# Sixteen expert-row steps are placed in the second S5 stage of a hybrid decoder step

**Profiler page.** How to read it: one execution, slowest core, us unless ns; L and a number is a source line. 1 busy time by engine, 2 the same in 40 slices (tenths; PEclk the granted TensorE clock), 3 DMA queues, 4 the chain that set the end, 5 groups by cost and what they waited for, 6 DMA issues and landing times.

```text
span 4094.6 us, 50900 instructions
## 1 busy us (share of the span) xinstructions
PE 3708.1 (91%) x21387; PEld 3130.8 (76%) x21387; DVE 2512.0 (61%) x4084; ACT 293.3 (7%) x747; POOL 764.7 (19%) x627
## 2 busy tenths in 40 slices
PE   6899799999997799879995779999998998999997
PEld 4677677777786688767885668888787887888886
DVE  3319920012488985676888857666667666666765
ACT  1010010010000010001001200000000000000000
POOL 1000000000000022242332224222323222232320
PEclk9899899999998999989997889999999999999999
DMA  9564345475332269997886979999999999999995
GB/s 326 219 252 170 133 173 188 165 263 199 143 135 93 93 250 401 420 377 302 314 334 235 311 283 421 421 421 421 418 421 415 421 421 400 421 421 421 421 399 206
DMA packets 204458, 1254.15 MB, mean 306 GB/s; under 512 B 19991, under 2 KB 53263, under 8 KB 53942
## 3 DMA queue, kind: packets, MB, share of 16 engines
q1 hardware_dynamic: 84631, 611.24, 38.4%
q0 software_dynamic: 85360, 613.98, 36.8%
q10 hardware_dynamic: 34240, 25.69, 2.0%
HBM read 1224.65 MB, written 26.54 MB: 306 GB/s over the span
## 4 chain that ended last, share of the span: by engine, by line
DMA 37%; PE 36%; DVE 20%; issue 4%; POOL 1%; ACT 0%; DVEq 0%; SPq 0%; POOLq 0%; ACTq 0%
PE banks L589 25%; DMA arena<-peer_v,arena 22%; DMA arena<-peer_u,arena 12%; PE banks L883 6%; DVE arena L1266 3%; DVE arena L1256 2%; PE banks L612 2%; POOL arena L519 1%; PE banks L571 1%; DMA arena<-w_ada 1%; DVE arena L1928 1%; PE banks L912 1%; DVE arena L1554 1%; DVE arena L1925 1%; DVE arena L1564 1%
## 5 line engine op out<-in xcount | busy, mean ns | idle before, releaser
L883 PE MATMUL banks<-arena 128*128 128x256 f32 x8192 | 1800.1, 382 | 89.6 <-DVE arena L1952 64.2
L883 PEld LDWEIGHTS banks<-arena 128*128 128x128 f32 x8192 | 1567.0, 192 | 315.8 <-issue 80.6
L589 PE MATMUL banks<-arena 128*128 128x256 f32 (+1 forms) x6432 | 1524.1, 397 | 10.1 <-DMA arena<-w_out 4.8
L589 PEld LDWEIGHTS banks<-arena 128*128 128x128 f32 x6432 | 1224.9, 192 | 275.0 <-issue 12.5
L1266 DVE SCALAR_TENSOR_TENSOR arena<-arena 128x2048 f32<-128x2048 f32 x285 | 670.1, 2351 | 384.0 <-DMA arena<-peer_v,arena 381.9
L1256 DVE SCALAR_TENSOR_TENSOR arena<-arena 128x2048 f32<-128x2048 f32 x288 | 654.5, 2291 | 228.7 <-DMA arena<-peer_u,arena 223.6
L519 POOL DMA_INDIRECT arena<-peer_u,arena x288 | 417.5, 1450 | 1920.7 <-DVE arena L1256 893.8
L519 POOL DMA_INDIRECT arena<-peer_v,arena x288 | 322.0, 1118 | 817.9 <-DVE arena L1266 741.5
L571 PE MATMUL banks<-arena 128*128 128x128 f32 (+4 forms) x413 | 75.6, 318 | 88.1 <-DVEq L1237 40.6
L1147 ACT ACTIVATE arena<-banks 128x256 f32<-128x256 f32 x128 | 48.7, 383 | 1400.3 <-PE banks L883 1400.3
L571 PEld LDWEIGHTS banks<-arena 128*128 128x128 f32 (+4 forms) x413 | 52.4, 160 | 111.3 <-DVEq L1237 41.7
(11 more groups left out here) (265 smaller groups left out, 1623.6 us busy)
## 6 DMA issues: line engine op xcount, KB each, us to landing
arena<-peer_ut SPq DMA_DIRECT2D x128, 1024.0 KB, 9.2
arena<-peer_vd SPq DMA_DIRECT2D x128, 1024.0 KB, 9.1
arena<-w_ada SPq DMA_DIRECT2D x96, 1024.0 KB, 7.3
arena<-w_in SPq DMA_DIRECT2D x96, 1024.0 KB, 4.9
arena<-w_out SPq DMA_DIRECT2D x32, 1024.0 KB, 9.0
arena<-peer_wq SPq DMA_DIRECT2D x32, 1024.0 KB, 4.9
arena<-w_proj_b SPq DMA_DIRECT2D x16, 1024.0 KB, 4.9
arena<-w_proj_a SPq DMA_DIRECT2D x16, 1024.0 KB, 7.6
```

The costliest lines, as they stand in the source:

```text
L589: last = mm(out, w, src[:, b, :], start=k == 0, stop=k == len(blocks) - 1)
L883: last = mm(dense_out(m), slab16[j][:, k, :], rows[:, k, :], start=k == 0, stop=k == KD - 1)
```

**Timings so far.**

| what | value |
|---|---|
| median of 3 runs | 4095.2 us (4093.64 to 4100.22) |
| profiled execution, its own time | 4097.19 us |
| span of the profile | 4094.6 us |
| PE busy | 3708.1 us (91%) |
| DVE busy | 2512.0 us (61%) |
| POOL busy | 764.7 us (19%) |
| HBM read | 1224.65 MB, 306 GB/s over the span |
| the chain that ended last | DMA 37%, PE 36%, DVE 20%, issue 4% |

**Task.**

```python
def _s5_branch(u, h0, ...):
    ...
    ap_re, ap_im, h_re, h_im = lax.associative_scan(_cplx_combine, (a_r, a_i, bu_re, bu_im), axis=1)
    ...
def _peer(x, w_q, keys, u_tab, v_tab):
    ...                                    # top 16 of each half, then top 16 of 256: expert, gate
    def block(args):
        xc, ec, gc = args
        act = jax.nn.gelu(jnp.einsum('nd,nkd->nk', xc, u_tab[ec]).astype(jnp.float32), approximate=False)
        return jnp.einsum('nk,nkd->nd', gc * act, v_tab[ec])
```

**Patch.**

`CHUNKS * NB` is 16. One row step is run after each unit of the second S5 stage, so every later stage constant is larger by 16 and 390 steps, not 406, are left for the dense stage. Buffer 5 is taken into the round of buffers from step 16 on, not from step 3 on.

```diff
-AFTER_S5 = 0
+AFTER_S5 = CHUNKS * NB
 AFTER_POOL = AFTER_S5 + 8
 AFTER_PB = AFTER_POOL + 16
...
 for _n in range(STEPS_END + LAST_STEPS):
-    _open = [0, 1, 2] + ([3, 4] if _n >= AFTER_HOTS else []) + ([5] if _n < U_END[2] else [])
+    _open = [0, 1, 2] + ([3, 4] if _n >= AFTER_HOTS else []) + ([5] if AFTER_S5 <= _n < U_END[2] else [])
...
                         if b == 0 and c > 0:
                             outputs(uaT[p][:, :, L * c - L:L * c], L)
+                        if p == 1:
+                            steps(NB * c + b + 1)
```

**Effect.** The kernel needs nearly the same time, 0.2% less.

The changed kernel took 4088.44 us (median of 14 runs, 4082.63 to 4095.07), the kernel before on the same chip 4096.92 us (14 runs, 4093.64 to 4100.22). The ratio is 0.998 with a 95% interval of 0.9973 to 0.9987: it is 8.5 us faster, a small gain that is clear of the noise. The time lies within the range of the forecast, but the forecast was 3 us the other way.

The account below looks back on a forecast made before the run. The prediction took VectorE to bound S5 and full DMA engines the dense stage, with TensorE limiting 2515 to 2860 us. It summed 4095.2 + 33 - 31 + 1 = 4098 us, range 4078 to 4118.

Parts of the forecast that it names:

- S5 pays VectorE time: In S5: sixteen dots of 2291 ns add 36.7 us of VectorE time, less 4 us of filled waits, so +33 us.
- The rows' transfers are free in S5: In S5: the sixteen steps' gathers fit into almost idle DMA engines (share 0.26 in one chunk), at no counted cost.
- Three rows no longer fetched ahead when S5 ends: After S5: the sixth buffer opens only then, so fetched-ahead rows are used up and the next start late, +1 us.
- The dense stage returns 31 us: In the dense stage: sixteen fewer rows save 40 us of DMA time, counted as -31 us without 2515 to 2860 us.
- so there a lighter DMA returns little: Dense stage, 2515 to 2860 us: TensorE is busy 342.36 of 345 us, so this share of the 40 us is dropped.
- The way to faster: Whole kernel: the dense stage returns the full 40 us and S5's waits are filled, about 4087 us; chance of faster 0.26.
- TensorE's clock as a way to slower: In S5: TensorE, idle longer in each unit, is granted less clock; one way to near 4114 us, chance of slower 0.34.

**Why the prediction was right or wrong.**

The main cause of the measured 8.5 us: a row step costs VectorE time in S5, 31.3 us for sixteen, and DMA time in the dense stage, 36.6 us for sixteen between the two traces, because VectorE is the limit of the one stage and the DMA engines are the limit of the other. With the 16 transfers alone taken out of the dense stage of the old kernel it took 4057.24 us, 41 us less than its 4098.39 us; with VectorE's work in the same 16 steps made small it took 4097.81 us, no change. With the 16 dots in S5 of the changed kernel made small, and their transfers left, it took 4059.28 us, about 30 us less than the changed kernel.

- **S5 pays VectorE time, forecast +33 us.** Right, and somewhat too much: +31.3 us. The forecast was sixteen dots of 2.291 us, 36.7 us, less 4 us of idle time that they fill. VectorE's busy time grew by 35.4 us only, as the next instruction starts 2.22 us after a dot does. The idle time fell by 4.1 us: the 5.1 us of waits for TensorE are gone, but some 1 us of other idle time came in.
- **The rows' transfers are free in S5.** Right: the DMA share rose from 0.24 to 0.39, and with the dots made small the stage was 193.3 us long, against 190.8 us without any row step.
- **Three rows no longer fetched ahead when S5 ends, forecast +1 us.** Nothing to be seen: from the end of S5 to the dense stage the changed kernel gained 1.0 us.
- **The dense stage returns 31 us.** This is the step that failed, the largest error of the sum: it returned 36.6 us between the two traces, and 38.6 us in the trace of the changed kernel with small dots in S5, whose dense stage is the same. The full transfer time of sixteen rows, 16.8 MB at 417 GB/s, is 40 us; the forecast took off the share of the stretch from 2515 to 2860 us, "so there a lighter DMA returns little", since TensorE was busy there 342.36 of 345 us. TensorE was indeed unable to go faster there, but it was not the limit of the stage: it ran ahead of VectorE, which waited for rows and fell from 4.4 us behind at product 48 of the 256 to 28.1 us behind at product 88, near the stretch's end. With eight transfers taken out in that stretch alone, the old kernel gained 18 us (4079.98 against 4098.39 us): TensorE was 3.6 us earlier at product 88 and 17.7 us earlier 24 products later. Between the two it no longer had to wait for VectorE, as it did in the old kernel, directly at VectorE's sums (4.7 us) and through ScalarE (6.2 us). In the change the same is seen in VectorE's lag at product 88, 28.1 us before and 17.6 us after, and in TensorE's waits for VectorE's sums, 64.2 us before and 29.4 us after.
- **Sum.** With the measured terms: 31.3 - 1.0 - 36.6 = -6.3 us. The traces differ by 8.5 us; the other 2.3 us lie ahead of S5, in work that did not change, and are put down to the spread between two executions. From the 4095.2 us that the forecast started from, the terms give 4088.9 us, and from the later median of 4096.92 us they give 4090.6 us, against 4088.44 us measured; that the first is so near is in part luck. The way to faster was named with "the full 40 us, with the waits in S5 filled: about 4087 us", and given a chance of only 0.26. It is close to what happened.
- **TensorE's clock as a way to slower.** The granted clock in S5 did fall, from a mean of 0.88 of full speed to 0.84, with TensorE idle for longer while it waited for VectorE. It cost nothing that can be seen: with small dots the clock in the same stretch was 0.83, and the stage was within 3 us of its old length, about what the small dots themselves take (2.8 us).

The DMA engines moved 421 GB/s in the stretch from 2515 to 2860 us, with the change and without it. The Trainium skill, page "DMA: Bandwidth & Descriptors", section "Where 436 GB/s comes from", puts the ceiling of the 16 ports through which the DMA engines reach the on-chip memory at 435 GB/s; the trace agrees with a limit of that size, at 97% of it. An estimate from that page's figure: 16.8 MB at 435 GB/s are 38.6 us, where the measured 417 GB/s give 40 us. The page "Perfetto Trace Analysis" of the Trainium skill, section "Optimization Strategy", says that where the most contended engine changes between regimes, mixing the regimes may help. The trace agrees, at a small gain: the dense stage has full DMA engines and S5 has them at 0.24, but S5's own limit, VectorE, took back 31.3 of the 36.6 us.

**What to carry to other kernels.**

Moving work between two stages that have different limits trades one resource for another: price it by the engine's time in a stage that an engine limits, and by bytes in a stage that the DMA engines limit, each less the waits that it can fill. The outcome is the small difference of two large terms, here 31.3 and 36.6 us. An engine that is busy throughout a stretch need not be the limit of the stage if the engine behind it is falling further behind, as here from 4.4 to 28.1 us: measure the lag between producer and consumer at the two ends of the stretch before leaving that stretch out of a sum. To raise the gain here, rows would have to move into a stage in which both VectorE and the DMA engines have idle time; that was not tried.

**What the runs showed of the hardware that was not expected.**

Taking VectorE's work out of 16 row steps, some 34 us of it, changed the time by 0.6 us (4097.81 against 4098.39 us), although VectorE was busy about 65% of that stage: its wait for rows grew in its place. And a dot of 128x2048 floats took 2294 ns on average in S5 of the changed kernel and 2291 ns in its dense stage, so the gathers that GpSimd issued and the full DMA engines did not slow the operation itself. The Trainium skill, page "VectorE: DVE Perf Modes", in the section on the TRN2 errata, gives (N+151)/0.96 ns for adding two float32 tensors (tensor_tensor), 2291 ns at N = 2048; the trace agrees for the dots, another operation on two float32 tensors, at 2290 ns. The weighted sums, which also read a scalar for each partition, took 2351 ns; why was not tested:

```profile
L1266 DVE SCALAR_TENSOR_TENSOR arena<-arena 128x2048 f32<-128x2048 f32 x285 | 670.0, 2351 | 398.0 <-DMA arena<-peer_v,arena 397.0
...
L1256 DVE SCALAR_TENSOR_TENSOR arena<-arena 128x2048 f32<-128x2048 f32 x288 | 653.9, 2290 | 168.6 <-DMA arena<-peer_u,arena 162.5
```

These are rows of the changed kernel's page, part 5: busy us, mean ns of one, idle time before them and what ended it.
